# Splitting the first output projection, taking the norm sums earlier, and giving the once-used expert memory to the eighth item

### Which function is being tuned?

```python
def mixer_ab(x, norm, w_in, ...):
    z = rms_norm(x, norm) @ w_in
    ...
    y_a = jax.nn.gelu(z_gate) * rg_lru(xr, ...)
    y_b = multi_scale_pool(z_pool, w_pool, b_pool, pool_scale)
    return jnp.concatenate([y_a, y_b], axis=-1) @ w_out        # 1536 x 1024: "about"

def conv_ffn(x, norm, w_up, dw_w, dw_b, w_down):               # "f0" and "f1"
    h = rms_norm(x, norm) @ w_up
    g = causal_dwconv(h[..., :D_FF], dw_w, dw_b)
    return (jax.nn.gelu(g) * h[..., D_FF:]) @ w_down

def hier_moe(h, ...):                                          # "moe"
    ...
    for e in range(N_EXPERTS):
        a = jax.nn.silu(hf @ w_e_gate[e]) * (hf @ w_e_up[e])
        out = out + gates[:, e:e + 1] * (a @ w_e_down[e])
```

### What does the change do?

`about` is split like its neighbours: ScalarE and VectorE also make the high and low parts of its activations (`about_hi`, `about_lo`), and `row_phase` runs it. In `lead`, for `f0` and `f1`, the sums of squares come in the middle of the third slab instead of behind the first slab's low passes, and the column of the norm comes behind those low passes; the spreading of the norm's factor comes a step sooner. In both feed-forwards the split of slab "g" 2 stands behind other work. In the expert stage item 7 takes the once-used place instead of item 1, items 1 to 6 move one place down the ring, and ScalarE makes one copy of the first period later.

```diff
-ONCE = (1,)
+ONCE = (7,)
+EARLY_SUMS = ("f0", "f1")
...
-PAIRS = {n: i for i, n in enumerate(["abin", "q0", "f0", "pw1", "q1", "f1", "win", "moe"])}
+PAIRS, _n = {}, 0
+for _name, _k in [("abin", 8), ("about", 12)] + [(n, 8) for n in ("q0", "f0", "pw1", "q1", "f1", "win", "moe")]:
+    PAIRS[_name] = _n
+    _n += _k
...
-    return S0["about"] <= s < S0["q0"] or S0["cw"] <= s < S0["cw"] + CW
+    return S0["cw"] <= s < S0["cw"] + CW
...
-        once = {1: (early_h[:, 0:6:5, :], early_q[:, 0:2, :])}
+        once = {7: (early_h[:, 0:6:5, :], early_q[:, 0:2, :])}
-                sp.dma_start(ring_k[:, 2 * h:2 * h + 2, :], experts[order[3], :, 2 * h:2 * h + 2, :]) \
+                sp.dma_start(ring_k[:, 2 * h:2 * h + 2, :], experts[order[K_AT], :, 2 * h:2 * h + 2, :]) \
             load_experts(0)
-            load_experts(4, 1)
+            load_experts(3, 1)
                 if s == S0["brd"]:
                     sp.wait_ge(S("a2_scores"), before(4))
-                    load_experts(1, 0)
+                    load_experts(7, 0)
                 if s == S0["brd"] + 1:
-                    load_experts(1, 1)
+                    load_experts(7, 1)
                 if s == S0["brs"] + 2:
                     wait_slab(sp, At(S0["win"] + 61))
-                    load_experts(2)
+                    load_experts(1)
-            load_experts(4, 0)
-            for m in (7, 5, 6):
-                for slot in range(4 * (m - 5), 4 * (m - 5) + 4):
+            load_experts(3, 0)
+            for m in (6, 4, 5):
+                for slot in range(4 * (m - 4), 4 * (m - 4) + 4):
...
+            def about_hi(k):
+                if k < 4:
+                    wait_emptied(act, USE0["gk"] + 5 * k + 2)
+                else:
+                    act.wait_ge(S("ya_ready"), k - 3)
+                A.done(act.activation(yh[:, k, :], z[:, 16 + k, :] if k < 4 else xr[:, k - 4, :], ACT.Copy), pair_hi)
             for n in range(4):
                 split(At(gate_slab(n) + AHEAD))
+                if n:
+                    about_hi(n - 1)
...
             A.done(act.activation(z[:, 8:16, :], z[:, 8:16, :], ACT.Sqrt, scale=0.25), S("root"))
+            about_hi(3)
             for n in range(8):
                 if n < 7:
                     split(At(S0["v0"] + n + 1 + AHEAD))
+                if n >= 3:
+                    about_hi(n + 1)
             for n in range(8):
+                if n < 3:
+                    about_hi(n + 9)
                 split(At(S0["about"] + n + AHEAD))
...
-                    if j != 1:
+                    if j not in (1, 2):
                         split(slab("g") + AHEAD)
                     A.done(act.activation(cf[:, j % 2, :], cf[:, j % 2, :], ACT.Gelu_apprx_tanh), S("ffn_act"))
+                    if j == 1:
+                        split(At(glu_slab(base, J, "g", 2) + AHEAD))
...
-                back_out(q)
+                if q:
+                    back_out(q)
                 wait_slab(act, At(gu_slab(q) + 7))
+                if q == 0:
+                    back_out(0)
...
+            def about_lo(k):
+                dve.wait_ge(pair_hi, PAIRS["about"] + k + 1)
+                V.done(dve.tensor_tensor(yl[:, k, :], z[:, 16 + k, :] if k < 4 else xr[:, k - 4, :],
+                                         yh[:, k, :].bitcast(F32), ALU.subtract), pair_lo)
+            for k in range(3):
+                about_lo(k)
             split(At(S0["v0"] + AHEAD))
+            about_lo(3)
             for n in range(8):
-                if n < 7:
+                if n < 4:
                     split(At(S0["v0"] + n + 1 + AHEAD))
...
                 V.done(dve.tensor_tensor(xr[:, n, :], z[:, 8 + n, :], z[:, n, :], ALU.mult), S("ya_ready"))
+                if n >= 4:
+                    split(At(S0["about"] + n - 4))
                 if n == 4:
                     v0_out(0)
-            v0_out(1)
-            splits(S0["about"], 11)
+            for n in range(1, 11):
+                if n < 9:
+                    about_lo(n + 3)
+                split(At(S0["about"] + n + AHEAD))
+                if n == 1:
+                    v0_out(1)
             take_sums("about")
...
                         pe.matmul(pw[(u0 + n) % 4][:, 0:T], w_at(wl, n, k), ah[:, k, :], start=False, stop=False)
+                        if name in EARLY_SUMS and (n, k) == (LEAD - 1, 4):
+                            sq_sums(name)
                 lows(0)
+                if name in EARLY_SUMS:
+                    norm_column(name)
+                    lows(1)
+                    lows(2)
+                    return
...
-                        col_slab(g + 1, u0 + 2 * j + 1, a_pair, None, spread_at(name, 2) if j == 1 else None, True)
+                        col_slab(g + 1, u0 + 2 * j + 1, a_pair, None, spread_at(name, 1) if j == 1 else None, True)
...
-            for n in range(12):
-                s = At(S0["about"] + n)
-                wait_raw(pe, s)
-                if n < 4:
-                    wait_emptied(pe, USE0["gk"] + 5 * n + 2)
-                else:
-                    pe.wait_ge(S("ya_ready"), n - 3)
-                for c in range(KC):
-                    last = tile1(acc_of(c), s, c, z[:, 16 + n, :] if n < 4 else xr[:, n - 4, :],
-                                 n == 0 and c % 2 == 0, n == 11, skip_group_check=True)
...
+            row_phase("about", range(12), lambda k: pe.wait_ge(pair_lo, PAIRS["about"] + k + 1), None)
```

More of the change, by code:

```diff
@@ L263, in split_no @@
         return s - PLAIN - (s - S0["gk"] + 2) // 3
-    if s < S0["about"]:
-        return s - PLAIN - 4
-    return s - PLAIN - 4 - 12 - (0 if s < S0["cw"] else CW)
+    return s - PLAIN - 4 - (0 if s < S0["cw"] else CW)
 def by_vector(s):
@@ L803, in split @@
                     wait_slab(act, At(max(n for n in range(S0["cw"]) if n % SPLIT == s.base % SPLIT)))
-                elif S0["q0"] <= s.base < S0["q0"] + SPLIT:
-                    wait_slab(act, s + -(SPLIT + 12))
                 elif s.base >= PLAIN + SPLIT:
@@ L1408, in pair_lo_parts @@
                 for c in range(KC):
-                    dve.wait_ge(pair_hi, KC * PAIRS[pair] + c + 1)
+                    dve.wait_ge(pair_hi, PAIRS[pair] + c + 1)
                     V.done(dve.scalar_tensor_tensor(al[:, c, :], x[:, c, :], gain_of(gain, c),
@@ L1522, in _ @@
                     for c in range(KC):
-                        dve.wait_ge(pair_hi, KC * PAIRS["abin"] + c + 1)
+                        dve.wait_ge(pair_hi, PAIRS["abin"] + c + 1)
                         V.done(dve.tensor_tensor(in_pair[:, 1, c, :], ax[:, c, :], in_pair[:, 0, c, :].bitcast(F32),
@@ L2329, in lows @@
                         if n == 0:
-                            pe.wait_ge(pair_lo, KC * PAIRS[pair] + k + 1)
+                            pe.wait_ge(pair_lo, PAIRS[pair] + k + 1)
                         last = pe.matmul(pw[(u0 + n) % 4][:, 0:T], w_at(wh, n, k), al[:, k, :], start=False,
@@ L2339, in lead @@
                         if n == 0:
-                            pe.wait_ge(pair_hi, KC * PAIRS[pair] + k + 1)
+                            pe.wait_ge(pair_hi, PAIRS[pair] + k + 1)
                         pe.matmul(pw[(u0 + n) % 4][:, 0:T], w_at(wh, n, k), ah[:, k, :], start=(k == 0), stop=False)
                         pe.matmul(pw[(u0 + n) % 4][:, 0:T], w_at(wl, n, k), ah[:, k, :], start=False, stop=False)
+                        if name in EARLY_SUMS and (n, k) == (LEAD - 1, 4):
+                            sq_sums(name)
                 lows(0)
+                if name in EARLY_SUMS:
[3 more added lines that the diff above has]
+                    return
                 if name == "mix":
@@ L2574, in _ @@
                     if n == PLAIN:
-                        pe.wait_ge(pair_lo, KC * PAIRS["abin"] + k + 1)
+                        pe.wait_ge(pair_lo, PAIRS["abin"] + k + 1)
                     if n >= PLAIN:
@@ L2622, in _ @@
             pe.wait_ge(S("v0_out"), TT)
-            for n in range(12):
-                s = At(S0["about"] + n)
-                wait_raw(pe, s)
-                if n < 4:
-                    wait_emptied(pe, USE0["gk"] + 5 * n + 2)
-                else:
-                    pe.wait_ge(S("ya_ready"), n - 3)
-                for c in range(KC):
-                    last = tile1(acc_of(c), s, c, z[:, 16 + n, :] if n < 4 else xr[:, n - 4, :],
-                                 n == 0 and c % 2 == 0, n == 11, skip_group_check=True)
-                    if n == 11 and c < KC - 1:
-                        last.then_inc(acc_full, 1)
-                last.then_inc(slab_done, 1)
+            row_phase("about", range(12), lambda k: pe.wait_ge(pair_lo, PAIRS["about"] + k + 1), None)
             def cross_layer(l):
```

### What does the profiler show before the change?

The page is one execution under the profiler, slowest core; times in us unless marked ns, Lnnn a source line. Parts: engine busy times, 40 slices in busy tenths (PEclk is TensorE's granted clock), DMA queues, the critical chain, the costliest instruction groups (busy, mean ns, idle before and its releaser), DMA issues.

```text
span 1615.3 us, 27010 instructions
## 1 busy us (share of the span) xinstructions
PE 1470.9 (91%) x10556; PEld 1176.3 (73%) x10556; DVE 847.5 (52%) x1661; ACT 594.0 (37%) x995; POOL 328.6 (20%) x195
## 2 busy tenths in 40 slices
PE   9999999999999999999999999999997566666687
PEld 7988998999999698899999888888952122121155
DVE  4973567777777666777776864868610000000001
ACT  4570454444453364544445333656411000000001
POOL 1300005555540000355554442000000000000000
PEclk9999999999999999999999999999999878778799
DMA  8564634655558453465562666344899999999997
GB/s 320 180 223 152 211 107 157 196 181 184 173 189 231 158 183 118 131 208 183 182 192 70 220 247 190 98 181 159 326 393 425 425 423 423 427 424 424 425 424 319
DMA packets 78245, 398.97 MB, mean 247 GB/s; under 512 B 8512, under 2 KB 11840, under 8 KB 66368
## 3 DMA queue, kind: packets, MB, share of 16 engines
q1 hardware_dynamic: 76848, 393.33, 66.0%
q10 hardware_dynamic: 1296, 4.23, 0.7%
HBM read 392.99 MB, written 1.05 MB: 244 GB/s over the span
## 4 chain that ended last, share of the span: by engine, by line
PE 62%; issue 28%; DVE 6%; ACT 2%; DMA 1%; POOL 1%; SPq 0%; DVEq 0%; POOLq 0%; ACTq 0%
PE pw L2252 13%; PE pw L2254 7%; PE acc L2245 5%; PE acc L2246 5%; PE acc L2247 5%; PE pw L2245 3%; PE pw L2247 3%; PE pw L2246 3%; PE acc L2259 3%; DVE wl L1369 2%; PE pw L2390 1%; PE pw L2392 1%; PE pw L2391 1%; PE acc L2431 1%; PE pw L2341 1%
## 5 line engine op out<-in xcount | busy, mean ns | idle before, releaser
L808 ACT ACTIVATE wh<-raw 128x1024 fp32r<-128x1024 f32 x326 | 342.2, 1054 | 283.8 <-PE pw L2254 90.8
L2252 PE MATMUL pw<-a_pair,wh 128*128 128x512 f32 x952 | 337.5, 398 | 4.7 <-POOL wl L1258 2.6
L1369 DVE TENSOR_TENSOR wl<-raw,wh 128x1024 fp32r<-128x1024 f32 x223 | 276.9, 1244 | 93.2 <-ACT wh L808 93.0
L1258 POOL TENSOR_TENSOR wl<-raw,wh 128x1024 fp32r<-128x1024 f32 x103 | 252.2, 2449 | 309.4 <-ACT wh L808 307.6
L2254 PE MATMUL pw<-a_pair,wl 128*128 128x256 f32 x952 | 266.5, 280 | 0.0
L2252 PEld LDWEIGHTS pw<-a_pair,wh 128*128 128x128 f32 x952 | 178.9, 188 | 46.9 <-DVE cf L1707 5.7
L1269 POOL TENSOR_TENSOR small<-small 128x2 f32<-128x2 f32 x12 | 13.8, 1152 | 896.2 <-DVE small L1386 452.0
L2245 PE MATMUL acc<-yh,wh 128*128 128x256 f32 x672 | 192.0, 286 | 0.0
L2246 PE MATMUL acc<-yh,wl 128*128 128x256 f32 x672 | 190.1, 283 | 0.0
L2247 PE MATMUL acc<-yl,wh 128*128 128x256 f32 x672 | 190.0, 283 | 0.0
L2254 PEld LDWEIGHTS pw<-a_pair,wl 128*128 128x128 f32 x952 | 179.7, 189 | 0.0
(11 more groups left out here) (383 smaller groups left out, 2712.9 us busy)
## 6 DMA issues: line engine op xcount, KB each, us to landing
raw<-in_stream SPq DMA_DIRECT2D x355, 512.0 KB, 3.5
raw<-in_experts SPq DMA_DIRECT2D x27, 2048.0 KB, 40.0
ring_w<-in_experts SPq DMA_DIRECT2D x18, 2048.0 KB, 32.9
ring_y<-in_experts SPq DMA_DIRECT2D x28, 1024.0 KB, 36.9
ring_a<-in_experts SPq DMA_DIRECT2D x10, 2048.0 KB, 35.4
early_e<-in_experts SPq DMA_DIRECT2D x9, 2048.0 KB, 37.9
ring_k<-in_experts SPq DMA_DIRECT2D x9, 2048.0 KB, 35.8
ring_b<-in_experts SPq DMA_DIRECT2D x10, 1024.0 KB, 34.4
```

Of the source, the lines that this page charges most:

```text
L808: A.done(act.activation(wh[:, s.base % SPLIT, :], raw[:, slot_of(s.base), :], ACT.Copy), w_hi)
L1258: G.done(pool.tensor_tensor(wl[:, s.base % SPLIT, :], raw[:, slot_of(s.base), :], wh[:, s.base % SPLIT, :].bitcast(F32), ALU.subtract), w_ ...
L1369: V.done(dve.tensor_tensor(wl[:, s.base % SPLIT, :], raw[:, slot_of(s.base), :], wh[:, s.base % SPLIT, :].bitcast(F32), ALU.subtract), w_lo_v)
L2252: pe.matmul(bank[:, 0:2 * T], wh[:, s.base % SPLIT, w], pair, start=start, stop=False, skip_group_check=True)
```

### How fast was the old version?

| what | value |
|---|---|
| median of 3 runs | 1618.42 us (1618.18 to 1619.49) |
| profiled execution, its own time | 1617.29 us |
| its span in the trace | 1615.3 us |
| TensorE matmul busy | 1470.9 us (91%) |
| VectorE / ScalarE / GpSimd busy | 52% / 37% / 20% |
| HBM read | 392.99 MB |

### Did it help?

Run time went down by 0.71%.

| | kernel before | changed kernel |
|---|---|---|
| median | 1618.30 us (1617.80 to 1619.49, 4 runs) | 1605.93 us (1605.71 to 1608.34, 4 runs) |
| ratio | | 0.9929, 95% interval 0.9916 to 0.9943 |
| profiled execution, its time and span | 1617.29, 1615.3 us | 1605.71, 1603.8 us |
| TensorE matmul busy | 1470.9 us | 1469.4 us |
| VectorE, ScalarE busy | 847.5, 594.0 us | 864.2, 609.8 us |

The kernel became 12.4 us faster, between 9 and 14 us by the interval. TensorE's busy time fell by 1.5 us only, though in the projection alone it fell from 41.4 to 34.6 us: in the expert stage, where the DMA sets the pace, it came out higher. From the sums of squares ahead of that stage to the end the same 2365 records show 325.9 us busy in place of 320.6, at a mean granted clock of 0.86 in place of 0.88. The busy sum doesn't show this change; start times do.

What follows compares the result with a forecast made beforehand. TensorE was taken to bound the kernel up to the expert stage and the DMA within it. The terms 9 - 1 + 2.5 + 1.5, or 12 us off 1618.4, gave 1606.4 us, between 1601.5 and 1611.5.

Steps and rivals of the forecast that it cites:

- TensorE bounds the kernel up to the experts, and time saved there reaches the end: Before the expert stage: TensorE is busy nine tenths or more in every slice, so saved time moves everything behind forward.
- The projection saves 9 us, by passes of half 0.23 us: First output projection: three passes of 256 columns take about 0.33 us a product, 96 products 31 to 33 us.
- VectorE has room for the splits, at 1 us of waiting: Projection stage: splits bring VectorE to 27 us of work in 32 us; 1 us of waiting for the first slabs.
- The feared slower end: Projection: splits queue behind gated outputs, the stage takes 48 us, the kernel ends near 1625; chance of slower 0.03.
- The feed-forward starts give 2.5 us, about half of their waits: Two feed-forward starts: earlier sums and later splits recover about half of waits of 1.4 and 1.0 us, 2.5 us.
- The order of the expert memory gives 1.5 us: Expert stage: freeing each place an item sooner may recover 1 to 2 us of unused DMA time, summed as 1.5.

### Why was the prediction right in its sum, and where its terms were off?

The main cause of the 12.4 us is the first output projection on TensorE. Split into three passes with rounded operands it takes 34.6 us where its fp32 products took 41.44 us, and everything behind it moves forward. With this split undone and the rest of the change kept the kernel took 1612.69 us, 6.8 us more than the changed kernel; the sums of squares behind the projection then started 6.65 us later. Most of the rest comes from the starts of the two feed-forwards: with their changes alone the kernel took 1613.23 us, 4.7 us less than before. The forecast of 1606.4 us against 1605.93 us measured had two terms that were too large, one that was too small and a price that was not paid. That these misses nearly cancel is luck.

- **TensorE bounds the kernel up to the experts, and time saved there reaches the end: held.** With one of the three passes left out as well (a less exact product), the sums of squares behind the projection started 7.6 us sooner still and the kernel ended 8.5 us sooner, though the expert stage is full of DMA in both. Its transfers moved with the front work: the first refill of one place of the expert ring was issued at 1180.82 us before, at 1170.16 in the changed kernel and at 1162.66 with the pass left out. With the split alone, though, the kernel gained only 4.7 us (interval 3 to 7). In its profiled execution 0.4 us went into a longer wait in the first cross attention, which the changed kernel has too, and 0.4 us into a longer wait for a GpSimd split at the second feed-forward start, which the changed kernel no longer has. Another 2.8 us went in the banded attentions: 1.7 us where the granted clock fell, and 1.1 us in passes that were 2% slower there for a cause not known. The changed kernel shows neither.
- **The projection saves 9 us, by passes of half 0.23 us: mis-sized.** A pass over 512 columns takes 0.23 us, but one over 256 columns 0.12 us, not 0.11. 288 passes of 0.12 us are 34.6 us and not 31 to 33. The saving on TensorE is 6.9 us, and 6.65 us at the next sums of squares. The Trainium skill (TensorE: Matmul & The Clock Gate, Back-to-back issue gap) has 262 cycles of a warm clock for 256 columns as the isolated gap, 109 ns. This trace, at a granted clock of 1.00 and with a weight load for every pass, has 120 ns, and the measurement decides.
- **VectorE has room for the splits, at 1 us of waiting: held, with no waiting at all, but narrowly.** It was forecast at 27 us of work in the stage and measured at 25.7 us of 34.6. The second to fourth slabs were ready 0.3 to 0.4 us before TensorE asked for them; with one pass less TensorE waited 2.3 us there. The feared slower end (each slab costs about 3 us behind the gated outputs and the first comes 12 us late, so that the stage takes 48 us) had the pace of these slabs nearly right: VectorE's splits start 2.85 us apart there. But TensorE asks for a slab every 2.88 us, the first one was ready 1.6 us ahead, and behind the gated outputs splits start down to 1.5 us apart. The forecast had no row for how close these paces are.
- **The feed-forward starts give 2.5 us, about half of their waits: too little.** Of 4.6 us of waits for a GpSimd split and for the convolution's output at both starts 0.5 us stayed. With the earlier sums of squares, the earlier spreading of the norm's factor and the split of one weight slab moved behind other work, and nothing else changed, the sums of squares behind the second feed-forward came 3.9 us sooner and the kernel took 1613.23 us, 4.7 us less (interval 3.2 to 7.0). Without the moved split they came 1.2 us sooner and the time did not differ measurably (interval of the ratio 0.9990 to 1.0008), so the moved split on top of the others carries most; by itself it was not run. ScalarE had stood 2.53 us for another operand with that split queued behind it.
- **The order of the expert memory gives 1.5 us: not seen.** Alone it issued the second refill 1.7 us sooner and raised the DMA share of 20 us from 0.91 to 0.98, as argued, but the kernel took 1618.47 against 1617.93 us, with an interval from 1.9 us faster to 1.0 us slower. With the feed-forward changes beside it the kernel took 1612.69 us, and 1613.23 us with these alone, which can't be told apart either.

In the traces the account is 6.65 us (projection) + 3.9 us (feed-forward starts) - 0.4 us (a longer wait for the exponentials of the first cross attention) = 10.2 us up to the expert stage; the sums of squares ahead of that stage moved by 10.3 us. From there to the end the changed kernel's execution was 0.8 us shorter, and 0.4 us had been gained ahead of the first value product, which is within the scatter of executions. The 0.8 us may be more than scatter: the three profiled executions with the split projection took 448.2 to 448.7 us from there to the end, the five without it 449.1 to 450.2 us. Why isn't shown. The medians differ by 0.8 us more than the two profiled executions do.

### What carries over to other kernels?

Price a pass by a row of its own shape: half the columns cost more than half the time, and over 288 passes that was 2 us. The trace of the kernel before had such a row, 0.12 us for a pass of 256 columns right behind the projection. Before work moves onto an engine with free time, compare when each piece becomes ready with when it is asked for; a busy share of 74% hid a margin of 0.3 us. The wait at the feed-forward starts was made by order and not by work. At such a place look at what the engine that is late stood waiting for, with the needed work queued behind it.

### What was not expected of the hardware?

- An fp32 product of 128 x 128 weights and 256 columns takes 0.43 us, against 3 x 0.12 = 0.36 us for three rounded passes: splitting saves a sixth on TensorE, and is paid for with 1.22 us of VectorE and 1.05 us of ScalarE for each slab of 128 x 1024.
- Executions of code that is identical up to that point start the first value product between 108.2 and 110.3 us. Single executions are therefore compared from a landmark inside them.
- In two of the eight profiled executions the granted clock fell once ahead of 1200 us, towards the lower of its two levels, 1.2 GHz of 2.4. In the kernel with only the projection split it was 0.52 and 0.62 of full speed for 2 us each, right behind a wait of TensorE of 0.7 us; sixteen small products of the attentions then took 2.67 us. The kernel before did the same work behind the same wait at a clock of 1.00, in 1.58 us. In the kernel with only the feed-forward starts changed it was 0.55 and 0.60 between 1166 and 1170 us, with no named wait just ahead.
- At a granted clock of 1.00 the same passes of the banded attentions' input projection took 59.97 or 59.98 us in six profiled executions and 61.12 us in two, those of the kernels with only the projection split and with only the memory order changed. No wait is named in either; the cause is open.
